# GpSimd instead of VectorE multiplies attention's probabilities by the band mask in a hybrid decoder layer on eight cores

### Which function is being tuned?

```python
# h = rms_norm(x); one projection of h gives q | k | v | z_a | z_s | xBC | dt | gates
def window_attention_prompt(q, k, v, sinks):        # WINDOW = 128, 16 heads, 4 kv heads, HEAD_DIM = 64
    ...
    d = qpos[:, :, None] - kpos[:, None, :]         # key block: the previous and the own 128 tokens
    mask = (d >= 0) & (d < WINDOW) & (kpos[:, None, :] >= 0)
    o = sink_attention(qb, band(k), band(v), mask, sinks)
    ...
def sink_attention(q, k, v, mask, sinks):
    s = jnp.einsum('bnqkgd,bnskd->bnkgqs', q, k).astype(jnp.float32) * (HEAD_DIM ** -0.5)
    s = jnp.where(mask[None, :, None, None], s, -jnp.inf)
    ...
    p = p / (p.sum(-1, keepdims=True) + jnp.exp(sk - m))
    return jnp.einsum('bnkgqs,bnskd->bnqkgd', p.astype(v.dtype), v)
# beside it, from the same h: a Mamba-2 branch (causal conv on xBC, chunked scan, chunk 128, grouped norm)
# merged = sigmoid(g_a) * (o_a * silu(z_a)) @ w_attn + sigmoid(g_s) * y_ssd @ w_ssd ;  y = x + merged @ w_out
# the sample group: 128 sequences of 8 tokens against cached keys, values and states
```

### What does the change do?

The product of Pt with the mask moves from VectorE's queue to GpSimd's, with the same operands, the same wait for ScalarE's exponential and the same increment of `s_pm`, for which TensorE waits before `at`. In GpSimd's queue it stands in the order of the steps, behind the weight loads of earlier steps and ahead of those of later ones. The sample tile's attention isn't touched.

```diff
@@ vector_program
-                elif k == 'sc':
-                    _, _, c, i8 = s
-                    x = n_at(t, c, i8)
-                    _, b, u = bank(s)
-                    P = Pt[x % 6]
-                    dve.wait_ge(free[b], fcount[b, u])
-                    if is_first(t) and c == 0:
-                        V.tensor_tensor(out=P[:, 128:256], in0=P[:, 128:256], in1=cb[:, C_M4 + 128:C_M4 + 256], op=ALU.mult)
-                        V.tensor_tensor(out=P[:, 384:512], in0=P[:, 384:512], in1=cb[:, C_M4 + 128:C_M4 + 256], op=ALU.mult).then_inc(s_pm, 1)
-                    else:
-                        V.tensor_tensor(out=P[:], in0=P[:], in1=cb[:, C_M4:C_M4 + 512], op=ALU.mult).then_inc(s_pm, 1)
@@ pool_program
-                if k == 'sout':
+                if k == 'sc':
+                    _, _, c, i8 = s
+                    x = n_at(t, c, i8)
+                    _, b, u = bank(s)
+                    P = Pt[x % 6]
+                    pool.wait_ge(free[b], fcount[b, u])
+                    if is_first(t) and c == 0:
+                        G.tensor_tensor(out=P[:, 128:256], in0=P[:, 128:256], in1=cb[:, C_M4 + 128:C_M4 + 256], op=ALU.mult)
+                        G.tensor_tensor(out=P[:, 384:512], in0=P[:, 384:512], in1=cb[:, C_M4 + 128:C_M4 + 256], op=ALU.mult).then_inc(s_pm, 1)
+                    else:
+                        G.tensor_tensor(out=P[:], in0=P[:], in1=cb[:, C_M4:C_M4 + 512], op=ALU.mult).then_inc(s_pm, 1)
+                elif k == 'sout':
```

### What did one profiled run look like?

One profiled execution on the slowest core, in us unless ns is written; L12 is line 12 of the kernel. 1 busy time (PEld: TensorE's weight loads), 2 busy tenths in 40 slices (PEclk: granted clock), 3 DMA queues, 4 the chain that ended last, 5 costly groups with the idle time before them and its releaser, 6 DMA issues.

```text
span 4109.0 us, 76702 instructions; the slowest of 8 cores (4082.8 to 4109.0 us)
## 1 busy us (share of the span) xinstructions
PE 2770.4 (67%) x23288; PEld 2004.5 (49%) x23516; DVE 2311.3 (56%) x5530; ACT 1744.3 (42%) x4559; POOL 364.9 (9%) x641
## 2 busy tenths in 40 slices
PE   4565676777777777868686868686767677645313
PEld 2353464546464546545464545555555464522313
DVE  5263565657575757464757575666666565511344
ACT  3351545454544545453545354535454545411200
POOL 1000000000000000001010101010000000015200
PEclk8787899999899989989898999898999999875556
DMA  8767344444435352516262626253534344389556
GB/s 171 165 177 205 116 165 146 157 149 152 160 129 182 128 178 94 196 64 249 75 235 66 227 76 226 84 203 108 183 126 163 130 160 147 118 230 116 78 174 205
DMA packets 217829, 628.13 MB, mean 153 GB/s; under 512 B 58340, under 2 KB 137188, under 8 KB 155144
## 3 DMA queue, kind: packets, MB, share of 16 engines
q0 software_dynamic: 117376, 523.56, 40.5%
q1 hardware_dynamic: 100056, 99.64, 8.0%
HBM read 598.44 MB, written 71.44 MB: 163 GB/s over the span
## 4 chain that ended last, share of the span: by engine, by line
PE 32%; DMA 24%; issue 17%; DVE 16%; ACT 9%; POOL 1%; DVEq 1%; ACTq 0%; SPq 0%; POOLq 0%
PE bank L547 14%; DMA wbuf<-wbf 11%; DMA wbf<-wbuf 4%; PE bank L755 4%; PE bank L765 3%; DMA sss<-gT 3%; PE bank L594 2%; DVE acc L1198 2%; ACT Eb L1002 2%; DVE yt L1311 2%; DVE yt L1306 2%; ACT Pt L961 1%; DVE ogf L1252 1%; DMA wbuf<-wall 1%; DMA sss<-qT 1%
## 5 line engine op out<-in xcount | busy, mean ns | idle before, releaser
L547 PE MATMUL bank<-hT,wbuf 128*128 128x256 bf16 (+2 forms) x8160 | 1099.4, 287 | 184.6 <-DVE ogf L1252 69.9
L547 PEld LDWEIGHTS bank<-hT,wbuf 128*128 128x128 bf16 x8160 | 809.0, 104 | 363.5 <-issue 209.2
L1198 DVE SCALAR_TENSOR_TENSOR acc<-bank,prm_sb,acc 128x256 f32<-128x256 f32 x1152 | 548.9, 482 | 219.8 <-ACT acc L886 132.5
L1442 POOL DMA_DIRECT2D wbuf<-wbf x432 | 228.4, 529 | 3386.4 <-PE bank L547 2745.0
L886 ACT ACTIVATE acc<-bank,prm_sb 128x256 f32<-128x256 f32 x384 | 175.7, 466 | 483.2 <-PE bank L547 483.2
L594 PE MATMUL bank<-wbuf,hT 128*128 128x512 bf16 x1036 | 266.4, 410 | 105.5 <-DMA wbuf<-wbf 77.2
L755 PE MATMUL bank<-ynT,wbuf 128*128 128x256 bf16 (+1 forms) x2176 | 272.3, 282 | 78.1 <-DMA wbuf<-wbf 64.3
L1208 DVE SCALAR_TENSOR_TENSOR t<-bank,prm_sb,rope_sb 128x256 f32<-128x256 f32 x192 | 89.7, 480 | 392.4 <-ACT qsq L919 391.8
L902 ACT ACTIVATE xbcT<-acc,prm_sb 128x256 bf16<-128x256 f32 (+1 forms) x408 | 201.2, 497 | 186.6 <-DVE acc L1198 185.9
L755 PEld LDWEIGHTS bank<-ynT,wbuf 128*128 128x128 bf16 x2176 | 214.4, 102 | 120.3 <-issue 86.3
L1033 ACT ACTIVATE gT<-bank 128x256 bf16<-128x256 f32 (+1 forms) x272 | 100.3, 375 | 365.5 <-DMA sss<-gT 189.8
(11 more groups left out here) (236 smaller groups left out, 5484.5 us busy)
## 6 DMA issues: line engine op xcount, KB each, us to landing
wbuf<-wbf POOLq DMA_DIRECT2D x432, 1024.0 KB, 7.0
xin<-xp SPq DMA_DIRECT2D x64, 512.0 KB, 11.4
wbuf<-wall POOLq DMA_DIRECT2D x27, 1024.0 KB, 9.9
wbf<-wbuf POOLq DMA_DIRECT2D x27, 1024.0 KB, 11.9
yp<-sttr SPq DMA_DIRECT2D x64, 256.0 KB
gT<-sssm SPq DMA_DIRECT2D x22, 512.0 KB, 4.7
sss<-gT SPq DMA_DIRECT2D x22, 512.0 KB, 5.5
qT<-sssm SPq DMA_DIRECT2D x10, 512.0 KB, 4.7
```

Of the source, the lines that this page charges most:

```text
L547: i = T.matmul(bk[:, 0:n], lhsT=wbuf[ws][:, kc, cj * 128:(cj + 1) * 128], rhs=src[:, kc, 0:n], start=(kc == 0), stop=(kc == 7))
L1198: V.scalar_tensor_tensor(out=a, in0=src, scalar=w, in1=a, op0=ALU.mult, op1=ALU.add).then_inc(s_taps, 1)
L1442: G.dma_start(out=wbuf[w][:], in_=wbf[g] if t else wall[g]).then_inc(ld_w[w], 16)
```

### What were the times without the change?

| | |
|---|---|
| time, median of 3 | 4122.69 us (4115.38 to 4135.67) |
| profiled execution, time / span | 4110.03 us / 4109.0 us |
| spans of the eight cores | 4082.8 to 4109.0 us |
| granted TensorE clock, mean of a core | 0.857 to 0.865 |
| busy PE / PEld / DVE / ACT / POOL | 67% / 49% / 56% / 42% / 9% |
| chain that ended last: PE / DMA / issue / DVE / ACT / POOL | 32% / 24% / 17% / 16% / 9% / 1% |

### What did the forecast say?

VectorE's queue order was taken to bound the attention stretch. Products saved 50 us, idle time 10 us, interference cost 48 us: -50 - 10 + 48 = -12 us, so 4110 us, range 4045 to 4210 us.

### Faster or slower?

Change in run time: +1.3%.

| | before | the change |
|---|---|---|
| time, median | 4120.85 us (4115.38 to 4135.67) | 4179.97 us (4175.91 to 4248.59) |
| ratio to before, 95% interval | 1 | 1.0130 (1.0101 to 1.0159) |
| profiled execution, time | 4110.03 us | 4180.15 us |
| spans of the eight cores | 4082.8 to 4109.0 us | 4126.4 to 4179.0 us |
| busy VectorE, slowest core | 2311.3 us | 2336.4 us |

The kernel became 1.3% slower. The busy time of VectorE (DVE) didn't fall by the 100.9 us of the products that it lost, it rose by 25 us.

A forecast was written before the change was run, and what follows sets the result against it.

The forecast's parts named there:

- What bounds the stretch: In each prompt tile's attention stretch no engine is full; VectorE's queue order limits the pace, VectorE busy 42.05 of 57 us.
- The gain: On VectorE: half of the 240 products' 100.9 us, 50 us, and an eighth of 81.3 us idle, 10 us, saved.
- The latency hides: In attention on GpSimd: the product is used two score pairs later, so its latency should hide; no cost counted.
- The length of the product: On GpSimd: a two-input product of 512 columns takes 0.7 to 1.3 us, 170 to 310 us in all.
- The interference: Two thirds of GpSimd's products hold VectorE up by 0.6 us each, 96 us; half on the path, 48 us lost.
- The rival named: Every product holds VectorE up 0.8 us, 192 us lost for 101 saved, about 4210 us; slower had chance 0.35.

### Why was the prediction wrong?

The forecast was 4110 us, slightly faster; the kernel took 4180 us against 4121. The time lies inside the range given, 4045 to 4210 us, and a slower kernel had a chance of 0.35; the direction was missed. The main cause of the loss: in almost every tile one VectorE operation was held up through a whole run of GpSimd products that stood without a gap behind a weight load, 5.43 us for one that takes 0.69, and attention, which goes through VectorE's queue, stood still with it. One line that made GpSimd wait for its own product after each one brought the time from 4180 to 4085 us, 0.8% under the kernel before (ratio 0.9918, 0.9888 to 0.9948). A wait only behind each load, after the first product, cut that operation to 2.12 us and brought a tile's attention stretch (first exponential to last reciprocal) from 60.2 us back to the 57.3 us of before. A wait only before each load left a run of four behind it, the stretch at 59.1 us and the time at ratio 1.0104.

- **What bounds the stretch: right.** The prediction said that VectorE's one queue, which serves attention, scan and norms, sets the pace of attention. With the product left out on both engines the ratio to before was 0.9823 (0.978 to 0.9866), and a tile's attention stretch fell from 57.3 to 52.7 us. It is VectorE's occupation and not the step's latency that counts: with a memset on GpSimd in the product's place, for which the matmuls wait, the stretch was 52.6 us.
- **The gain: right.** It was put at 60 us, half of the products' 101 us and an eighth of the idle time ahead of them. The product's removal gave 1.77%, 73 us by the ratio (55 to 91 us by its interval).
- **The latency hides: right, but for the first tile.** The product was said to have slack, because its result is used two score pairs later. With a memset of 1.11 us in its place, for which the matmuls wait as well, the ratio was 0.9859 (0.982 to 0.9898), beside 0.9823 without any step: the intervals overlap, and the stretches of tiles 2 to 16 are alike, 52.6 and 52.7 us. With GpSimd waiting after each product, the product ends 2.49 us after the exponential instead of 2.01 us, and the kernel is faster. Where the profile shows the product itself on the chain for 1.16 us, that is a moment, not the cause. In the first tile, where GpSimd's queue also waits for weights to be stored, the stretch took 61.6 us with the memset and 52.1 without: about 9 us, once. That the step stands behind those waits is the likely reason, it wasn't isolated.
- **The length of the product: right.** From two small copies it was put at 0.7 to 1.3 us; its median is 1.154 us. The Trainium skill, "GPSIMD Engine Reference", section "Performance versus the Vector engine", gives about 2.6 cycles for an element of a two-input operation at 1.2 GHz, which makes an estimate of 1.11 us for 512; the trace agrees.
- **The interference: the step that failed.** The prediction took two thirds of the products to hold VectorE up by 0.6 us each, 96 us, and counted half of that, 48 us, on the path. The sum of the holds was nearly right: 113 us a core. Its weight on the path wasn't half: from the kernel without a product to the changed one the ratio goes from 0.9823 to 1.0130, 127 us in place of 48, of which the first tile's 9 us may be latency. The holds were taken as many equal small ones. In the trace there are two kinds. Wherever GpSimd's products stand without a load ahead of them, an operation of VectorE waits for one product at most, never over 0.97 us, also with three more to come: 44 us a core. Behind a load it waits for all that is left of the run, 4.5 us on average where four are left: 69 us a core, nearly all in one operation a tile. With the wait after each product 75 us of holds are left, none over 0.99 us, and by the ratios that kernel is 39 us slower than the one without a product; the 38 us of holds more in the change cost 87 us. After a long hold TensorE waited 6.0 us in one piece for the bank that ogf frees, against 2.8 us before. That the slack of a queue that is busy three quarters of the time takes up part of the short holds is the likely reason for the difference; no run isolated it. And short holds aren't always cheap: where GpSimd did an idle product and VectorE kept its own, 121 of 163 us of holds were under one product's length, and the kernel was 3.4% slower than before.
- **The rival named.** The prediction's slow case had every product hold VectorE by 0.8 us, 192 us in all, and 4210 us. The direction and the interference were those of the measurement. The sizes were not: the holds came to 113 us, unevenly spread, and weighed more each.

The Trainium skill, "SBUF — State Buffer", section "SBUF: two separate sides", says that a VectorE operation with two SBUF inputs and a GpSimd operation that reads SBUF take turns on a shared pair of ports, whole instruction by whole instruction. The holds of up to 0.99 us beside a product of 1.15 us agree. The same section says that a GpSimd instruction which only writes doesn't hold a two-input operation: yb<-yt,zs kept its 692 ns beside 256 memsets; of another two-input operation 72 of 1024 were held all the same, all of them behind a weight load. It also says that whichever starts first keeps the ports; in the profile yb<-yt,zs starts 0.21 us behind the load's issue but 0.40 us ahead of the first product, and still ends behind the last of four. A copy that began during the first product of such a run also stayed to its end, 3.88 us. So here the measurement decides, with the reserve that the profile's spans on GpSimd are rough.

What stays open is why a run behind a load doesn't let VectorE in while the same products elsewhere do. The runs show the condition, not the mechanism.

### What carries over to other kernels?

Before work moves from VectorE to GpSimd, count which of VectorE's other operations can collide with it, and ask how GpSimd's instructions stand in its queue: a hold here lasted one product at most, but a run of products behind a DMA issue stopped VectorE for the whole run, and that cost more per microsecond. Many short holds cost too. If GpSimd must both issue loads and compute, try a wait for its own result behind each operation, and check the maximum of VectorE's durations by line as well as the mean. Here the moved work was worth 1.8%, the interference, with a little latency in the first tile, took 3.1%, and one wait gave back all but 1%.

### What did the runs show of the hardware?

- VectorE operations beside GpSimd's products: with two SBUF operands (yb 0.69 us, S 0.68 us, zaT 0.29 us) they are held up; with one operand in PSUM (yt 0.68 us, ogf 0.28 us, hT 1.22 us) they kept their length in the change. A copy of 24 columns with a single SBUF operand, 0.18 us before, is held too: it took up to 4.11 us in the change.
- Beside memsets on GpSimd, which read nothing, two-input operations kept their length away from weight loads. All holds, 20 us a core, were behind loads: in eight cores 72 of 1024 operations Eb<-Eb,cbm (two SBUF operands) were held by over 0.1 us, two of them by 3.9 us, two ogf by 2.5 us, and the copy of 24 columns took 0.95 us on average instead of 0.18. Whether the load or the memsets held them wasn't parted.
- GpSimd is held up in turn: a product takes up to 1.91 us in the change instead of 1.15.
- A product of 128x512 bf16 takes 1.15 us on GpSimd and 0.42 us on VectorE.
